# Re-ordering the steps of a transformer block that runs beside a gather of expert rows

**Profile.** How to read it: one execution, slowest core, us unless ns; L and a number is a source line. 1 busy time by engine, 2 the same in 40 slices (tenths; PEclk the granted TensorE clock), 3 DMA queues, 4 the chain that set the end, 5 groups by cost and what they waited for, 6 DMA issues and landing times.

```text
span 4481.9 us, 45292 instructions
## 1 busy us (share of the span) xinstructions
PE 3650.4 (81%) x16837; PEld 2083.6 (46%) x16837; DVE 2019.6 (45%) x4626; ACT 1010.5 (23%) x2265; POOL 1386.3 (31%) x1494
## 2 busy tenths in 40 slices
PE   6788998999999778999997979776767766565555
PEld 3355534555555565444466967434544433111111
DVE  2565062633222583111125224587655655565553
ACT  3564022200000211100025122344122212112111
POOL 0000001162422000000000002656546676776776
PEclk8899999999999889999998989888878988766777
DMA  4232102222123123422221134988879999998998
GB/s 176 76 113 81 57 23 49 75 108 101 70 82 120 63 104 123 152 75 75 75 78 59 57 132 169 336 318 313 277 269 360 340 400 338 359 364 334 360 365 307
DMA packets 287765, 821.56 MB, mean 183 GB/s; under 512 B 24040, under 2 KB 60340, under 8 KB 284244
## 3 DMA queue, kind: packets, MB, share of 16 engines
q0 software_dynamic: 150832, 565.17, 34.2%
q1 hardware_dynamic: 136320, 253.22, 16.0%
q10 hardware_dynamic: 420, 0.62, 0.1%
HBM read 791.67 MB, written 27.26 MB: 183 GB/s over the span
## 4 chain that ended last, share of the span: by engine, by line
PE 57%; DVE 12%; POOL 11%; issue 7%; ACT 6%; DMA 4%; another core or an unknown queue 2%; SPq 0%; DVEq 0%; ACTq 0%; POOLq 0%
PE bank L722 25%; PE bank L2604 7%; POOL arena L1169 6%; POOL ring L1160 5%; PE bank L2837 3%; PE bank L2407 3%; PE bank L2564 2%; DVE ring L2264 2%; PE bank L2459 2%; PE bank L2323 1%; PE bank L587 1%; PE bank L2399 1%; PE bank L2699 1%; DMA arena<-in_peer_v,arena 1%
## 5 line engine op out<-in xcount | busy, mean ns | idle before, releaser
L1160 POOL DMA_INDIRECT ring<-in_peer_u,arena x512 | 553.0, 1080 | 1432.6 <-DVE arena L2223 1072.2
L2837 PE MATMUL bank<-arena 64*64 64x512 f32 x4096 | 681.9, 766 | 358.5 <-issue 296.7
L2264 DVE SCALAR_TENSOR_TENSOR ring<-ring,xT 128x1024 f32<-128x1024 f32 x512 | 615.6, 1223 | 284.3 <-DMA ring<-in_peer_u,arena 257.6
L1169 POOL DMA_INDIRECT arena<-in_peer_v,arena x512 | 583.7, 1140 | 198.6 <-issue 143.4
L722 PE MATMUL bank<-hT,ring 128*128 128x512 f32 (+1 forms) x1536 | 553.3, 522 | 5.1 <-ACT hT L637 5.1
L722 PE MATMUL bank<-arena,ring 128*128 128x512 f32 (+1 forms) x1536 | 551.3, 521 | 0.0
L2837 PEld LDWEIGHTS bank<-arena 64*64 64x64 f32 x4096 | 184.9, 160 | 766.1 <-issue 762.8
L722 PEld LDWEIGHTS bank<-hT,ring 128*128 128x128 f32 x1536 | 292.6, 191 | 264.1 <-issue 250.9
L722 PEld LDWEIGHTS bank<-arena,ring 128*128 128x128 f32 x1536 | 291.8, 190 | 258.1 <-issue 244.2
L2604 PE MATMUL bank<-hT,ring 128*128 128x256 f32 x1536 | 368.6, 399 | 45.0 <-DMA ring<-in_w_in 17.1
L2604 PEld LDWEIGHTS bank<-hT,ring 128*128 128x128 f32 x1536 | 302.8, 200 | 136.5 <-issue 56.9
(11 more groups left out here) (517 smaller groups left out, 4607.4 us busy)
## 6 DMA issues: line engine op xcount, KB each, us to landing
ring<-in_mlp_w SPq DMA_DIRECT2D x32, 2048.0 KB, 8.5
ring<-in_ada_w SPq DMA_DIRECT2D x24, 2048.0 KB, 13.0
s_store<-arena POOLq DMA_DIRECT2D x8, 2816.0 KB, 9.6
ring<-in_w_in SPq DMA_DIRECT2D x10, 2048.0 KB, 8.0
arena<-s_store SPq DMA_DIRECT2D x16, 1024.0 KB, 7.0
ring<-in_w_in SPq DMA_DIRECT2D x12, 1024.0 KB
ring<-in_w_out SPq DMA_DIRECT2D x4, 2048.0 KB, 8.0
ring<-in_s_w_glu SPq DMA_DIRECT2D x4, 2048.0 KB, 14.4
```

The costliest lines, as they stand in the source:

```text
L1160: pool.indirect_dma_start(u_row[k % ERING], None, I["peer_u_2"][0], bass.IndirectOffsetOnAxis(idxs[:, k // EXPERTS, k % EXPERTS:k % EXPERT ...
L1169: pool.indirect_dma_start(v_row[v % ERING], None, I["peer_v_2"][0], bass.IndirectOffsetOnAxis(idxs[:, v // EXPERTS, v % EXPERTS:v % EXPERT ...
L2264: dve.scalar_tensor_tensor(row, row, 1.0, h_tok[k // EXPERTS % 2], ALU.mult, ALU.mult, accum_out=dots[k // AGROUP % 2][:, k % AGROUP:k % A ...
L2837: last = pe.matmul(banks[2 * r + n][QUADS[r if y == 0 else 1 - r], :], diag[QUADS[r], s, :], v_row[s][QUADS[r], 512 * n:512 * n + 512], st ...
```

**Starting point.**

- median of 3 runs: 4483.84 us (4480.2 to 4505.13)
- profiled execution: 4483.77 us, span 4481.9 us
- TensorE busy, products: 3650.4 us (81%)
- VectorE busy: 2019.6 us (45%)
- ScalarE busy: 1010.5 us (23%)
- GpSimd busy: 1386.3 us (31%)
- DMA, whole span: mean 183 GB/s
- DMA, 3900 to 4200 us: 350 GB/s

**Computes.**

```python
def second_block(x, mem, ...):
    x = x + hybrid_mixer(rmsnorm_2(x, norm_mix_w), w_in, ...)
    x = x + memory_cross_attention(rmsnorm_2(x, norm_xattn_w), rmsnorm_2(mem, norm_mem_w), xattn_wq, xattn_wkv, xattn_wo)
    x = x + peer_ffn(rmsnorm_2(x, norm_ffn_w), peer_wq, peer_subkeys, peer_u, peer_v)
    return rmsnorm_2(x, norm_final_w)

def hybrid_mixer(h, w_in, ...):
    qkv, z, a_in, b_in, xr, gate = split(h @ w_in)         # qkv, z: 16 column blocks of 128
    q, k, v = split(silu(causal_dwconv(qkv, conv_qkv_w)))
    o = gated_delta_rule(l2norm(q) * dk ** -0.5, l2norm(k), v, g, beta)   # chunks of 64: a triangular solve, then a recurrence
    y_gdn = rmsnorm_2(o, gdn_norm_w) * silu(z)
    y_lru = rg_lru(causal_dwconv(xr, lru_conv_w, lru_conv_b), ...) * gelu(gate)
    return concat(y_gdn, y_lru) @ w_out

def memory_cross_attention(h, mem_n, wq, wkv, wo):
    q = h @ wq;  k, v = split(mem_n @ wkv)                 # k, v from the 256 memory tokens, the same for all 512
    return softmax(q k^T) v @ wo

def peer_ffn(h, wq, subkeys, u_tab, v_tab):
    idx, gate = top16_of_pairs(top16((h @ wq) . subkeys))  # 8 heads x 16 experts = 128 experts per token
    return sum_e gate_e * gelu(u_tab[idx_e] . h) * v_tab[idx_e]
```

**Modification.** The order of half 0 and half 1 is changed: all `qkv` projections come ahead of the norms of the keys and queries, `memsum` and two `xk` products go up into them, the remaining memory products stand behind each `ia`, the first two `ib`, the first three `sa`, and `os`, `or`, `on` (before: behind every `ia`, `ib` and four `sa`). In half 1, a second table of costs, `SIDE_CHAIN`, is added: before a named step its number of units is passed without work, and the total is larger by the sum of them. First and last tick of the placement are kept. No computation is changed.

```diff
+SIDE_CHAIN = {("mscl", 0): 30, ("w2", 0): 90, ("xscl", 0): 40, ("fscl", 0): 40, ("ktok", 0): 20, ("gs", 0): 20,
+              **{(step, lv): 8 for step in ("ia", "ib") for lv in range(6)}}
...
-    yield from steps("qkv", 8, 10) + steps("gs", 0, 4) + steps("gr", 0, 4) + steps("qkv", 10, 11) + steps("gn", 0, 4) + steps("gq", 4, 8)
-    yield from steps("qkv", 11, 12) + steps("gs", 4, 8) + steps("gr", 4, 8) + steps("z", 0, 1) + steps("gn", 4, 8) + steps("z", 1, 2)
-    if first:
-        yield from steps("vtok", 0, 2) + [("z", 2)] + steps("ktok", 0, 2) + [("z", 3), ("memsum", 0), ("pa", 0), ("pb", 0), ("pa", 1), ("pb", 1)]
-    else:
-        yield from steps("z", 2, 4) + steps("vtok", 0, 2) + steps("ktok", 0, 2) + [("pa", 0), ("pb", 0), ("pa", 1), ("pb", 1)]
-    yield "eye", 0
-    kv = iter((steps("xk", 0, 8) + steps("xv", 0, 8)) * first)
+    yield from steps("qkv", 8, 12) + steps("memsum", 0, 1) * first + steps("z", 0, 1)
+    yield from steps("gs", 0, 4) + steps("gr", 0, 4) + steps("z", 1, 2) + steps("gn", 0, 4) + steps("gq", 4, 8)
+    yield from steps("z", 2, 4) + steps("gs", 4, 8) + steps("gr", 4, 8) + steps("vtok", 0, 2)
+    yield from steps("xk", 0, 1) * first + steps("gn", 4, 8) + steps("xk", 1, 2) * first + steps("ktok", 0, 2)
+    kv = iter((steps("xk", 2, 8) + steps("xv", 0, 8)) * first)
+
+    def beside():
+        yield from [x for x in (next(kv, None),) if x]
+
+    yield from [("pa", 0), ("pb", 0), ("pa", 1), ("pb", 1), ("eye", 0)]
     for lv in range(6):
         yield "ia", lv
-        yield from [x for x in (next(kv, None),) if x]
+        yield from beside()
         yield "ib", lv
-        yield from [x for x in (next(kv, None),) if x]
+        if lv < 2:
+            yield from beside()
     yield from steps("uw", 0, 2)
     for n in range(4):
         yield "sa", n
-        yield from [x for x in (next(kv, None),) if x]
+        if n < 3:
+            yield from beside()
         yield "sc", n
         yield "so", n
-    yield from steps("os", 0, 4) + steps("or", 0, 4) + steps("on", 0, 4) + steps("w2", 0, 8)
+    for step in ("os", "or", "on"):
+        yield from steps(step, 0, 4)
+        yield from beside()
+    yield from steps("w2", 0, 8)
...
-    total = sum(SIDE_COST[s] for s, n in order if s != "pq")
+    total = sum(SIDE_COST[s] + SIDE_CHAIN.get((s, n), 0) for s, n in order if s != "pq")
     for step, n in order:
+        spent += SIDE_CHAIN.get((step, n), 0)
         if step == "pq":
```

**After the run.** New time over old: 1.0027, so close to no change.

The kernel after takes 4500.86 us (median of 42 runs, 4483.82 to 4515.26), the kernel before 4488.53 us in the same series (42 runs, 4462.66 to 4507.08). The ratio is 1.0027, with a 95% interval of 1.0018 to 1.0036: 12 us slower where 33 us less was forecast. The profiled execution after took 4496.37 us.

A forecast was written before the change was run, and what follows sets the result against it. It took TensorE's order to bound the first 256 tokens, and in-order queues shared with the gathers the rest: 4483.8 - 10 - 23 = 4451 us, 8 times in 10 between 4412 and 4488.

The forecast's parts named there:

- 23 us less from the tick loop: Steps of tokens 256 to 511 among the gathers: 35 us of GpSimd's waits go, 12 us come back, 23 us less.
- the strongest way to the other side: Denser projections and weight loads stall queues, bare inverse levels eat first gain: 30 us back against 10 to 15; slower 0.15.
- empty ticks make a step's input ready when its turn comes: Tick loop, tokens 256 to 511: empty ticks ahead of the waiting chains, 336 units beside 3,767, have inputs ready in time.
- 35 us of GpSimd's 95.7 us of waits go: GpSimd's waits for dot products that free a slot, 3080 to 3380 us: 35 of 95.7 us expected to go.
- 12 us come back from denser work: The same 204 ticks carry the work about 8% denser elsewhere, beside the gathers' work: 12 us expected back.
- 10 us less in the first 256 tokens: Before gathers: work moved into TensorE's waits fills 18 us; barer inverse levels give back 8 (1 to 3 each); 10 less.

**Why the prediction was wrong.**

The prediction said 4451 us: 10 us less from the first 256 tokens, whose steps run alone, and 23 us less from the tick loop, in which the steps of the other 256 tokens stand between gathers. Measured were 4500.86 us against 4488.53 us, slower by 0.27% (ratio 1.0027, 1.0018 to 1.0036). It also gave 4500 us as the strongest way to the other side, from denser projections, weight loads and bare inverse levels. That the measured time fell on this number is partly luck. Denser placement is part of what happened, but the wait for weights of `w_in` was 15.2 us against 17.1 us, summed over all projections, so it did not grow, and the first 256 tokens lost their gain mostly in another place than the inverse.

**The main cause is the added table of gaps, `SIDE_CHAIN`, which moves the steps of the second half onto ticks in which VectorE has to wait for them longer.** With the table alone in the old order the kernel took 4527.61 us against 4497.99 us (ratio 1.0054, 1.0034 to 1.0074); with the new order and no table it took 4503.13 us (1.0008, 0.9992 to 1.0024), and with only the first half changed 4506.2 us (1.0010, 0.9998 to 1.0023). In the traces VectorE sets the pace of the ticks 0 to 214: without its idle time they take 514.4 us before and 514.1 us after, its idle time grew from 284.5 to 295.8 us, and the ticks from 798.9 to 809.9 us.

Two stretches lose. Ticks 102 to 118, with the last four levels of the triangular inverse, went from 62.9 to 79.0 us; they take 62.4 and 61.8 us in the two kernels that keep the inverse in its old ticks (only the first half changed; new order and no table), and 75.5 us with the table alone. Ticks 193 to 214, with the output projection of the memory attention (`wo`), went from 68.8 to 83.4 us, and VectorE's waits for the products of `wo` grew from 17.7 to 28.2 us. Against these 30.7 us, and 2.3 us ahead of tick 102, stand 22.0 us won in ticks 118 to 193, 10.9 of them between the first and the last step of the output projection `w2`.

**Step "empty ticks make a step's input ready when its turn comes": failed.** An empty tick is hardly any time. VectorE passes one in 1.14 us (median of the 48 ticks from 20 to 213 of the kernel before with neither a step nor work for later experts; the longest took 1.23 us). The gap of 8 units ahead of each level of the inverse is 0.4 of a tick, by these 1.14 us about half a microsecond, and the wait of VectorE ahead of a subtraction of a level is up to 8.2 us. What had been covering it in part was other work of VectorE, the choices of keys and of pairs for later experts, which come at ticks fixed by the row number and take 6.4 and 7.0 us. In the kernel before, the level `ib` 3 stood in tick 108 behind such a choice and waited 1.67 us; after, it stands in tick 107, waits 6.16 + 0.75 us, and the choice comes on top. The level `ib` 2 was moved ahead of the choice in tick 104 in the same way, and went from 0.8 to 9.0 us. Over all six levels VectorE's idle time there went from 23.1 to 45.0 us, 13.4 us of it in these two; why two of the others lose some 8 us is not shown. Nor do the choices explain every level: with the table tripled one level stood right behind a choice and still waited 5.5 us. A kernel with one gap only, ahead of `w2` and so far behind the inverse, shows that no gap is needed for it: with its steps two or three ticks earlier, spread over the same 23 ticks, `ib` 2 and `ib` 3 ahead of both choices, the inverse took 105.1 us instead of 94.6 and ticks 102 to 118 took 75.6 us.

**Step "35 us of GpSimd's 95.7 us of waits go": failed.** Between 3080 and 3380 us 90.8 us are left, and over 2720 to 3550 us the waits rose from 194.3 to 212.4 us. A gather waits for the dot product of 8 rows earlier, that for its turn in VectorE's queue, and this turn stands behind whichever step waits. GpSimd's waits followed from VectorE's: in ticks 0 to 214 VectorE stood only 3.2 us before and 6.3 us after ahead of dot products. Freeing one step helps only if VectorE doesn't stand at the next one.

**Step "12 us come back from denser work": mis-sized, as far as is known.** The old order placed 9% closer with no gap took 4509.82 us against 4496.19 us (ratio 1.0035, 1.0021 to 1.0049): by the ratio 16 us, by the medians 14, where 12 were expected back against 35 gained. So gaps are not needed for a loss, and how much of the table's cost is its gaps and how much its closer placement stays open. Which ticks of that kernel lose is not shown either, since its profiled execution was 17 us below its median.

**The one gap that paid was the large one.** The 90 units ahead of `w2` are 4.5 ticks, among them that of a pair choice, and the last steps of the norm end ahead of them; `w2` 0 to `w2` 7 went from 51.9 to 41.0 us. Kept alone, the gap won the same (41.4 us), and the kernel took 4500.04 us, 1.0011 (0.9997 to 1.0024) of before: the ticks of the inverse and of `wo` had moved again, and took the gain.

**Step "10 us less in the first 256 tokens": right in its parts, wrong in its sum.** TensorE's waits of 8.80 and 6.51 us in the norms and ahead of the pair products did go, three inverse levels gave back 2.08 us each as was allowed for, and the norm of the recurrence's output began 8.3 us earlier. What failed is that the three memory products would fit into its wait at no cost. Each of them has to be copied out by ScalarE, and in its queue the first copy stands ahead of the roots of the norm. ScalarE's timeline, kernel before (start, us, [idle before]):

```profile
2583.25 1.33 ACT L1498 ACTIVATE ring<-ring 128x256 f32<-128x256 f32 x4
2585.32 0.47 ACT L599 ACTIVATE arena<-bank,small 128x256 f32<-128x256 f32 x1 [0.74 <-PE bank L2756]
```

Kernel after:

```profile
2574.98 1.33 ACT L1510 ACTIVATE ring<-ring 128x256 f32<-128x256 f32 x4
2582.82 0.38 ACT L1499 ACTIVATE arena<-bank 128x256 f32<-128x256 f32 x1 [6.51 <-PE bank L2725]
2583.10 0.47 ACT L611 ACTIVATE arena<-bank,small 128x256 f32<-128x256 f32 x1
```

From the squares to the first root passed 2.07 us before and 8.12 us after: 6 of the 8.3 us. TensorE filled its idle time by lengthening the chain that the time was waiting for. The rest went mostly to the first sixteen products of `w2`, 6.4 us instead of 5.0, and to `xq`, 30.9 instead of 29.6 us, with a granted clock of 0.92 against 0.95 between 2600 and 2660 us. The first gather came at 2763.3 us after and 2762.7 us before, so nothing was left of the gain; with the first half changed alone it came at 2762.6 us.

Left open: whether the new order in itself softens the table (1.0054 in the old order, 1.0027 in the new; the intervals overlap slightly), whether the new order costs a few us of its own, what share of the table's cost is closer placement, and where the two kernels whose profiled execution was their fastest, the tripled table and the closer placement, lose their time.

**What to carry to other kernels.**

A schedule that counts ticks is no schedule in time: here an empty tick lasted as long as VectorE, which set the pace, took to pass it (1.14 us), so a gap hides a chain only if other work of the waiting engine lies in it. Find the engine whose idle time accounts for the loop's time first; here the waits of GpSimd looked like the cost, and only followed from VectorE's. Before moving steps, list the ticks in which that engine has work fixed by something else, and put the consumer of a chain right behind one; the kernel before had this at two levels, and no run here tried to add more. A filler that has to be copied out belongs behind the chain's own work in the copying engine's queue; and where every step shares in-order queues with a stream, compare the time of each stretch between two named steps, as a gain in one is easily lost in the next.

**What the runs showed of the hardware beside this.**

The pace of the gathers behind the last steps went with the series of runs. From tick 214 to the last dot product the two traces of the first series took 882.3 and 882.8 us, the six of the later ones, on two chips, 899.4 to 902.9 us: 2% more, with little scatter among them. Between 3650 and 4400 us the DMA queues moved 357 and 356 GB/s in the first two and 348 to 351 GB/s in the six. The kernel before took 4488.53 us in the first series and 4497.99 and 4496.19 us in the later ones. Its only trace is of the first series, so the kernel itself is not compared across them. What makes this difference no run here shows. Traces of different series would have shown some 20 us that have nothing to do with either kernel, so the stretch with the steps and the stretch behind it have to be read apart.
